# The late two thirds of a modulation vector: from TensorE products to POOL products and ScalarE row sums

## The chip, the cores and the metric

The kernel runs on one core of a Trainium2 chip. The metric is the device time of one execution in microseconds (us), the median of the runs shown. The core's engines are TensorE (PE in the profile: matrix products; PEld is its weight load), VectorE (DVE), ScalarE (ACT), GpSimd (POOL) and SyncE (SP), whose queue issues the transfers here. On-chip memory is SBUF, 128 partitions; products are accumulated in PSUM.

## The reference

One layer of an encoder on two sequences of 1024 tokens and 1024 channels, in fp32. Each sub-layer is scaled, shifted and gated by a vector of 6144 values that comes from the sequence's condition `c`:

```
mod = jnp.dot(jax.nn.silu(c), w_ada) + b_ada              # w_ada 1024 x 6144
shift1, scale1, gate1, shift2, scale2, gate2 = jnp.split(mod, 6)
h = rmsnorm(x, g_mix) * (1 + scale1) + shift1
q, k, v, g_sw, p, gate_a, gate_b = jnp.split(h @ w_in, ...)
ret = retention(rotary(q), rotary(k), v)                  # both directions, 8 heads, chunks of 128
branch_a = silu(g_sw) * groupnorm(ret);  branch_b = (multiscale_pool(p) @ w_pool_grp) * pool_scale
x = x + gate1 * ((sigmoid(gate_a) * branch_a + sigmoid(gate_b) * branch_b) @ w_out)
h2 = rmsnorm(x, g_ffn) * (1 + scale2) + shift2
y = rmsnorm(x + gate2 * (conv_gated_mlp(h2)), g_final)
```

shift1 and scale1, the first third of `mod`, are wanted before the first projection. The late two thirds, gate1 to gate2, are wanted only after the mixing of the first sequence.

## The kernel before

Every engine's program is written by hand, in the order in which it runs; semaphores order the engines against each other. Tokens lie along the free axis and channels on partitions (x^T). An fp32 product is made of three passes with operands of reduced width (fp32r): a weight tile `w_raw` is split by ScalarE (`split`, L1383) into its high part and by POOL (`remainder`, L1813: w_raw minus the high part) into its low part, both in `w_split`; TensorE then runs high x high, high x low and low x high.

The mixing sub-layer of a sequence is done in four **head pairs**, and each pair takes eleven weight blocks of 128 x 1024, numbered 0 to 10. Blocks 0 to 3 give queries, keys and values (Q/K/V, four PSUM slots Q0 to Q3, L1252), blocks 4 to 10 the **units** P, GS0, GA0, GB0, GS1, GA1, GB1 (L883): P is the input of the pooling branch; the swish gate GS and the merge gates GA and GB come once for each of the pair's two heads. `w_raw` has two buffers, so the load of a block waits until the block before the last one is split and its remainder taken; POOL's remainder i waits for ScalarE's split i.

Within a pair, from the last Q/K/V block on, each engine's program reads so:

- TensorE: units P and GS0; turns TQ and TK, which transpose the rotated queries and keys (L1118); state products (L1282); scores (L1293), which need the turned queries `qT` and keys `kT` in SBUF; then unit GA0, the outputs, GB0 and the second head.
- ScalarE: split 5 as soon as Q3 is filled, the copies of V, split 6, the copy of P to SBUF (`p_copied`), split 7 once the rotation is done, a tanh of GS0, the copy of kT, split 8, and so on to split 10 and splits 0, 1 of the next pair.
- VectorE: the rotation of Q and K by products with cosine and sine out of PSUM (L2370) and sums in SBUF (L2380, L2381); decayed keys (L2392); the pooling of P by four levels of growing distance (L2519), two edges (L2527) and a difference (L2530); the copy of the turned queries `qT` out of PSUM (L2540); the swish of GS0; states (L2419) and scores.
- POOL: remainder after remainder; in pair 2 of sequence 0 also four sums of each of four weight units (L1889 to L1894).

The modulation vector is made on TensorE. `silT` holds silu(c) of both sequences as columns of 32 (two used, the others 0). The first third comes in the start of the kernel. The second and last third ("late parts", `ADA_PARTS` 3) belong to pairs 0 and 1 of sequence 0: SP loads eight tiles `ada_late` of 128 x 2048 each (`late_tile`, a ring of 3), TensorE makes four products of 32 x 512 of each tile (`late_product`, L1139), tiles 0 to 3 inside unit P and 4 to 7 inside GS0, and VectorE copies the rows out and adds the bias (`copy_ada`, L2217; `add_bias`, L2237) after four transposes of TensorE (`ada_turn`, L1150), in its program between the pooling difference and the copy of `qT`:

```
in_p = {4 + k: functools.partial(late_product, where, k) for k in range(4)}        # PE, pairs 0 and 1
in_gs0 = {k: functools.partial(late_product, where, 4 + k) for k in range(4)}
in_gs0[6] = functools.partial(ada_turn, pr + 2)
```

The state products of these pairs wait for the bias (`mod_based`), and so do the loads of the output weights (`out_unit_load`) in pair 2, since they take the place of `ada_late`. x^T of sequence 0 is loaded once at the start into `xT[0]`; it is read by the first norm and again by the output product of the mixing (`update_x`: x + gate1 * product).

Of the kernel before, what the change touches and what calls it, by code (L numbers as in the profile page):

```python
# [21 lines left out]
ACT = mybir.ActivationFunctionType  # L22
ALU = mybir.AluOpType
# [49 lines left out]
ADA_PARTS = 3  # L73
ADA_SLOT = (0, 0, 3, 3)
LATE_RING = 3
# [129 lines left out]
def encoder_program(nc, x, xt, vec, conv, w_ada, w_in, decay_f, decay_b, w_pool, w_out, w_up, w_down, consts, y):  # L205
    ctx = ExitStack()
    with ctx:
# [108 lines left out]
        ada_late = [at(f"ada_late{n}", kib, [P, ADA_COLS]) for n, kib in enumerate((96, 104, 204))]  # L316
        ada_rows_late = at("ada_rows_late", 212, [P, HALF])
# [27 lines left out]
        late_used = sem("ada_late_used")  # L345
# [12 lines left out]
        xt_in = [tally(f"xt_in{k}", 0, first=16, swap=16) for k in range(KC)]  # L358
# [249 lines left out]
        def _(sp):  # L608
# [14 lines left out]
            def late_tile(part, k):  # L623

                n = (part - 1) * KC + k
                if n == 0:
                    sp.wait_ge(ada_used, 2 * KC)
                if n == 2:
                    sp.wait_ge(*hlo_done.at(("first", 0, 0), KC + 4))
                if n == KC:  # L630
                    sp.wait_ge(*merged_stored(0, 0))
                if n >= LATE_RING:
                    sp.wait_ge(late_used, n - LATE_RING + 1)
# [159 lines left out]
            for seq in range(N_SEQ):  # L793
# [78 lines left out]
        def _(pe):  # L872
# [260 lines left out]
            def ada_rows_product(part, k, tile):  # L1133

                for g in range(ADA_GROUPS):
# [3 lines left out]
                    ins = pe.matmul(ps[rows_g, ADA_SLOT[part], 0:n], silT[:, k, :],  # L1139
# [3 lines left out]
            def ada_turn(part):  # L1143
# [4 lines left out]
                rows_of = ada_rows_late if part >= 2 else ada_rows[:, part, :]  # L1148
                for j in range(rows_of.shape[1] // P):
# [4 lines left out]
            def late_product(where, k):  # L1154
# [3 lines left out]
                if k == 0:  # L1158
                    pe.wait_ge(*v_done.at(where, 3))
# [1585 lines left out]
```

## Time and profile before

| what | us |
|---|---|
| median of 3 runs (lowest, highest) | 2656.4 (2655.79, 2657.33) |
| the profiled execution's own time | 2654.68 |
| its span in the profile | 2652.9 |
| TensorE busy (share) | 2610.1 (98%) |
| VectorE busy | 1574.2 (59%) |
| POOL busy | 1259.5 (47%) |
| ScalarE busy | 987.5 (37%) |
| late products L1139 busy (64 products, two records each) | 17.0 |

"Busy" is time in which an instruction of that engine runs. The span is one profiled execution from its first instruction to its last; the device time is a little longer. A view by stretches gives busy time of every engine in a window of the span, with the granted clock of TensorE (PEclk, 1.00 is full speed). A timeline gives runs of like instructions with their start, and in brackets the idle time of the engine ahead of them and what ended it ("<-PE ps L1252": TensorE's instruction of line 1252, which writes `ps`).

### The profile page before, as it was taken

Reading aid. Unit: us, or ns where it says so; the run is one execution under the profiler, and the core shown is the slowest. Engines: PE = TensorE matmul, PEld = TensorE weight load, DVE = VectorE, ACT = ScalarE, POOL = GpSimd, SP = SyncE. Lnnn points to the kernel's source line nnn. Section 1 sums busy time; section 2 is a strip of 40 time slices with the busy share of each in tenths; the row PEclk is TensorE's granted clock in tenths of the full one; section 3 lists DMA queues with packets and bytes.
Section 4 is the critical chain, followed back from the end, with each engine's and each line's share of the span. In section 5 each row is a group of like instructions: output and inputs, shape, how many; then the busy total and the mean of one; then the engine's idle time right before and its main releaser. Section 6 shows DMA issues by size and latency. Waiting matters only on the chain.

```text
span 2652.9 us, 32272 instructions
## 1 busy us (share of the span) xinstructions
PE 2610.1 (98%) x12220; PEld 2130.9 (80%) x12220; DVE 1574.2 (59%) x2055; ACT 987.5 (37%) x1430; POOL 1259.5 (47%) x844
## 2 busy tenths in 40 slices
PE   7999999999999999999999999999999999999998
PEld 4787888888778888878878888888887788888886
DVE  3663657376796666675848273645768655556434
ACT  5111111114654545555621111111246555555443
POOL 1121244225467777755652212122363877775645
PEclk9999999999999999999999999999999999999998
DMA  8415133205225554497631212121251333325764
GB/s 329 152 33 204 48 117 112 86 28 161 79 92 167 168 169 136 167 340 243 187 133 41 77 32 76 42 81 53 75 152 31 105 119 103 97 98 176 214 194 147
DMA packets 296345, 335.76 MB, mean 127 GB/s; under 512 B 15872, under 2 KB 189312, under 8 KB 294144
## 3 DMA queue, kind: packets, MB, share of 16 engines
q1 hardware_dynamic: 293312, 323.22, 37.5%
q10 hardware_dynamic: 2880, 10.49, 1.1%
q8 instruction: 98, 1.61, 0.2%
q14 instruction: 55, 0.45, 0.1%
HBM read 258.15 MB, written 75.50 MB: 126 GB/s over the span
## 4 chain that ended last, share of the span: by engine, by line
PE 89%; DVE 4%; ACT 2%; issue 1%; DMA 1%; POOL 1%; SPq 1%; POOLq 0%; DVEq 0%; ACTq 0%
PE ps L914 26%; PE ps L883 23%; PE ps L1075 14%; PE ps L1252 12%; PE ps L970 5%; PE ps L1007 1%; PE ps L1307 1%; PE ps L1282 1%; PE ps L1306 1%; PE ps L1118 1%; PE ps L1319 1%; POOL y_sq L1832 1%; PE ps L1139 1%; PE ps L1293 1%; DVE sq L2059 0%
## 5 line engine op out<-in xcount | busy, mean ns | idle before, releaser
L1857 POOL TENSOR_TENSOR f_w<-f_ring,f_w 128x512 fp32r<-128x512 f32 x434 | 596.4, 1380 | 395.8 <-ACT f_w L1462 390.8
L914 PE MATMUL ps<-hc_hi,f_w 128*128 128x512 f32 x2240 | 690.5, 389 | 3.6 <-ACT u_act L1538 2.9
L1813 POOL TENSOR_TENSOR w_split<-w_raw,w_split 128x1024 fp32r<-128x1024 f32 x88 | 223.9, 2548 | 677.8 <-ACT w_split L1383 677.8
L883 PE MATMUL ps<-h_hi,w_split 128*128 128x512 f32 x1792 | 500.8, 394 | 0.0
L914 PEld LDWEIGHTS ps<-hc_hi,f_w 128*128 128x128 f32 x2240 | 420.0, 188 | 93.3 <-ACT u_act L1538 3.7
L914 PE MATMUL ps<-hc_lo,f_w 128*128 128x512 f32 x1120 | 435.7, 389 | 0.0
L1075 PE MATMUL ps<-act_ring,f_w 128*128 128x512 f32 x1848 | 421.3, 390 | 1.6 <-DVE act_ring L2173 1.6
L1075 PEld LDWEIGHTS ps<-act_ring,f_w 128*128 128x128 f32 x1848 | 346.7, 188 | 75.1 <-issue 2.7
L883 PEld LDWEIGHTS ps<-h_hi,w_split 128*128 128x128 f32 x1792 | 332.1, 188 | 83.7 <-issue 17.2
L1462 ACT ACTIVATE f_w<-f_ring 128x512 fp32r<-128x512 f32 x434 | 269.8, 623 | 246.1 <-POOL f_ring L1867 109.7
L1252 PE MATMUL ps<-w_split,h_hi 128*128 128x512 f32 x1024 | 321.4, 395 | 5.6 <-DVE h_lo L2046 5.6
L883 PE MATMUL ps<-h_lo,w_split 128*128 128x512 f32 x896 | 276.6, 390 | 0.0
L2173 DVE TENSOR_TENSOR act_ring<-f_ring,act_ring 128x512 fp32r<-128x512 f32 x154 | 143.6, 938 | 175.6 <-ACT act_ring L1516 175.4
L914 PEld LDWEIGHTS ps<-hc_lo,f_w 128*128 128x128 f32 x1120 | 210.3, 188 | 43.4
L1252 PEld LDWEIGHTS ps<-w_split,h_hi 128*128 128x128 f32 x1024 | 191.9, 189 | 52.6 <-issue 10.3
L1252 PE MATMUL ps<-w_split,h_lo 128*128 128x512 f32 x512 | 199.9, 391 | 0.0
L883 PEld LDWEIGHTS ps<-h_lo,w_split 128*128 128x128 f32 x896 | 168.2, 188 | 35.8
L1393 ACT ACTIVATE bufB<-ps 128x1024 f32<-128x1024 f32 x32 | 32.8, 1025 | 367.9 <-PE ps L883 367.9
L1516 ACT ACTIVATE act_ring<-f_ring 128x512 fp32r<-128x512 f32 x154 | 97.2, 631 | 169.4 <-PE ps L1075 154.4
L1383 ACT ACTIVATE w_split<-w_raw 128x1024 fp32r<-128x1024 f32 x88 | 92.1, 1054 | 170.7 <-PE ps L1252 129.1
L970 PE MATMUL ps<-out_ring,f_w 128*128 128x512 f32 x672 | 155.3, 392 | 0.0
L970 PEld LDWEIGHTS ps<-out_ring,f_w 128*128 128x128 f32 x672 | 126.0, 188 | 27.8 <-issue 1.9
(210 smaller groups left out, 3226.1 us busy)
## 6 DMA issues: line engine op xcount, KB each, us to landing
f_ring<-in_w_up SPq DMA_DIRECT2D x160, 256.0 KB, 3.2
f_ring<-gated_out SPq DMA_DIRECT2D x154, 256.0 KB, 3.0
w_raw<-in_w_in SPq DMA_DIRECT2D x56, 512.0 KB, 4.2
gated_out<-gated_up SPq DMA_DIRECT2D x44, 512.0 KB, 4.1
f_ring<-down_sums SPq DMA_DIRECT2D x88, 256.0 KB, 3.0
gated_out<-t_gated SPq DMA_DIRECT2D x22, 768.0 KB, 6.1
f_ring<-in_w_down SPq DMA_DIRECT2D x66, 256.0 KB, 3.3
ada_late<-in_w_ada SPq DMA_DIRECT2D x16, 1024.0 KB, 5.7
```

Source lines behind the costliest of these rows:

```text
L883: ins = pe.matmul(ps[:, slot, b * HALF:(b + 1) * HALF], w[:, w_slot, col:col + P], a[:, k, b * HALF:(b + 1) * HALF], start=first and n == ...
L914: ins = pe.matmul(ps_row[:, half_of(bank)], a[:, cols], b, start=i in (0, 1, 3) and k == 0 and n == 0, stop=k == KQ - 1 and n == 2, skip_g ...
L970: ins = pe.matmul(ps_row[:, half_of(bank)], a[:, j * P:(j + 1) * P], b, start=i in (0, 1, 3) and c == 0 and o == 0, stop=c == PAIRS - 1 an ...
L1075: ins = pe.matmul(ps_row[:, half_of(bank)], a[:, j * P:(j + 1) * P], b, start=i in (0, 1, 3) and c == 0 and p == 0, stop=c == CHUNK_PAIRS ...
L1252: ins = pe.matmul(ps[:, slot, (t % 2) * HALF:(t % 2 + 1) * HALF], a[:, k, t * P:(t + 1) * P], w[:, ws, col:col + HALF], start=k == 0 and n ...
L1383: act.activation(w_hi[:, BLOCKS[where[0]][i][1], :], w_raw[:, i % 2, :], ACT.Copy).then_inc(hi_done.sem, 1)
L1393: act.activation(dst[:, :], ps[:, slot, :], ACT.Tanh, scale=0.5).then_inc(t.sem, 1)
L1462: act.activation(piece_slot(q)[:, 0, :], piece_raw(q), ACT.Copy).then_inc(piece_hi.sem, 1)
L1516: act.activation(act_of(where[1], m)[0], ring_slot(UP_LOADS + 2 * m + 1), ACT.Copy).then_inc(a_hi.sem, 1)
L1813: pool.tensor_tensor(w_lo[:, ws, :], w_raw[:, i % 2, :], w_hi[:, ws, :].bitcast(F32), ALU.subtract).then_inc(lo_done.sem, 1)
L1857: pool.tensor_tensor(piece_slot(q)[:, 1, :], piece_raw(q), piece_slot(q)[:, 0, :].bitcast(F32), ALU.subtract).then_inc(piece_lo.sem, 1)
L2173: dve.tensor_tensor(low, ring_slot(UP_LOADS + 2 * m + 1), high.bitcast(F32), ALU.subtract).then_inc(a_lo.sem, 1)
```

## The change

The late 4096 columns of the product are made without TensorE. The host hands over their weights transposed (`w_late`, 4096 x 1024: output channels in rows) and `c` as two rows. 32 tiles of 128 output channels x 1024 inputs are loaded, one each at 32 of the places `LATE_SLOTS` (pair, block), behind the weight block of that place in SP's queue (`late_load`, ring of 4). For each tile POOL multiplies by silu(c) of sequence 0 into `late_prod` and by that of sequence 1 in place (`late_product`, L1903 and L1905), right behind the remainder of the same block; ScalarE sums each product along its row (`late_total`: Copy with scale 0.5 and `accum_out`) straight into a column of `modT`. silu(c) is first built on all partitions: `c_row` is broadcast to 128 partitions, ScalarE takes tanh(c/2) (128 x 2048), POOL adds 1 and multiplies by c. VectorE adds all bias at once in pair 3 (`late_part`, behind `gate_a(1)`). The late products and transposes of TensorE, VectorE's copies and bias in pairs 0 and 1, and the two waits for `mod_based` are gone. The new buffers lie where x^T of sequence 0 lies, so its eight tiles are loaded a second time in pair 3, at block 9, after the last row sum; the output product's update of x waits for them.

```diff
@@ constants
-ADA_PARTS = 3
-ADA_SLOT = (0, 0, 3, 3)
-LATE_RING = 3
+ADA_SLOT = 0
+LATE_TILES = 4 * D // P
+LATE_RING = 4
+LATE_SLOTS = [(0, i) for i in (5, 6, 7, 8, 10)] + [(pr, i) for pr in (1, 2) for i in (*range(9), 10)] + [(3, i) for i in range(7)]
@@ buffers
-        ada_late = [at(f"ada_late{n}", kib, [P, ADA_COLS]) for n, kib in enumerate((96, 104, 204))]
-        ada_rows_late = at("ada_rows_late", 212, [P, HALF])
+        silu_rows = at("silu_rows", 0, [P, N_SEQ, D])
+        late_rows = [at(f"late_rows{n}", 8 + 4 * n, [P, D]) for n in range(LATE_RING)]
+        late_prod = [at(f"late_prod{n}", 24 + 4 * n, [P, D]) for n in range(2)]
+        tanh_rows = at("tanh_rows", 24, [P, N_SEQ, D])
@@ SP
-            def late_tile(part, k):
...
-                sp.dma_start(ada_late[n % LATE_RING][:, :],
-                             w_ada_v[:, k, part * ADA_COLS:(part + 1) * ADA_COLS]).then_inc(ada_in[n % LATE_RING], 16)
+            def late_load(n):
+
                 if n >= LATE_RING:
+                    sp.wait_ge(late_sum, 2 * (n - LATE_RING) + 2)
+                sp.dma_start(late_rows[n % LATE_RING][:, :], w_late[n * P:(n + 1) * P, :]).then_inc(ada_in[n % LATE_RING], 16)
...
                 if u:
                     sp.wait_ge(unit_out, 16 * u)
-                else:
-                    sp.wait_ge(mod_based, 4)
...
-                        if seq == 0 and pr < ADA_PARTS - 1:
-                            for k in {3: (0, 1, 2), 6: (3, 4, 5), 7: (6, 7)}.get(i, ()):
-                                late_tile(pr + 1, k)
+                        if seq == 0 and pr == 0 and i == 3:
+                            sp.wait_ge(*hlo_done.at(("first", 0, 0), KC + 4))
+                            for s in range(N_SEQ):
+                                sp.dma_start(silu_rows[:, s, :], c_row[s, :].partition_broadcast(P)).then_inc(vec_in, 16)
+                        if seq == 0 and (pr, i) in LATE_SLOTS:
+                            late_load(LATE_SLOTS.index((pr, i)))
+                        if seq == 0 and pr == 3 and i == 9:
+                            sp.wait_ge(late_sum, 2 * LATE_TILES)
+                            for k in range(KC):
+                                sp.dma_start(xT[0][:, k, :], xt[k * P:(k + 1) * P, :]).then_inc(xt_in[k].sem, 16)
@@ TensorE
-            def late_product(where, k):
...
-                ada_rows_product(part + 1, k, ada_late[n % LATE_RING]).then_inc(late_used, 1)
...
-                        elif seq == 0 and pr < ADA_PARTS - 1:
-                            pe.wait_ge(mod_based, pr + 3)
...
-                    in_p, in_gs0 = {}, {}
-                    if seq == 0 and pr < ADA_PARTS - 1:
-                        in_p = {4 + k: functools.partial(late_product, where, k) for k in range(4)}
-                        in_gs0 = {k: functools.partial(late_product, where, 4 + k) for k in range(4)}
-                        in_gs0[6] = functools.partial(ada_turn, pr + 2)
                     pe.wait_ge(*v_done.at(where, 1))
-                    unit(where, 4, "P", in_p)
+                    unit(where, 4, "P")
                     pe.wait_ge(*v_done.at(where, 2))
-                    unit(where, 5, "GS0", in_gs0)
+                    unit(where, 5, "GS0")
@@ ScalarE
+            def late_total(where, i):
...
+                n = LATE_SLOTS.index((pr, i))
+                for s, of_seq in enumerate((late_prod[n % 2], late_rows[n % LATE_RING])):
+                    act.wait_ge(late_mul, 2 * n + s + 1)
+                    act.activation(of_seq[:, :], of_seq[:, :], ACT.Copy, scale=0.5,
+                                   accum_out=modT[:, s, 16 + n:17 + n]).then_inc(late_sum, 1)
...
                     act.wait_ge(*q_block.at(where, 2))
                     split(where, 4)
+                    late_total(where, 3)
+                    if seq == 0 and pr == 0:
+                        act.wait_ge(vec_in, 48)
+                        act.activation(tanh_rows[:, :, :], silu_rows[:, :, :], ACT.Tanh, scale=0.5).then_inc(sil_tanh, 1)
...
                     split(where, 6)
+                    late_total(where, 4)
                     evac(where, "P", state[:, PAD:PAD + S], p_copied)
+                    late_total(where, 5)
                     act.wait_ge(*rope_done.at(where, 4))
                     split(where, 7)
...
                     split(where, 8)
+                    late_total(where, 6)
...
                     split(where, 9)
+                    late_total(where, 7)
...
                     split(where, 10)
+                    late_total(where, 8)
...
                     tanh_half(where, "GA1", bufB, ta_done)
+                    late_total(where, 10)
@@ POOL
+            def late_product(where, i):
...
+                n = LATE_SLOTS.index((pr, i))
+                rows = late_rows[n % LATE_RING][:, :]
+                if n == 0:
+                    pool.wait_ge(sil_step, 5)
+                if n >= 2:
+                    pool.wait_ge(late_sum, 2 * (n - 2) + 1)
+                pool.wait_ge(ada_in[n % LATE_RING], 32 + 16 * (n // LATE_RING + 1))
+                pool.tensor_tensor(late_prod[n % 2][:, :], rows, silu_rows[:, 0, :], ALU.mult).then_inc(late_mul, 1)
+                pool.wait_ge(late_mul, 2 * n + 1)
+                pool.tensor_tensor(rows, rows, silu_rows[:, 1, :], ALU.mult).then_inc(late_mul, 1)
+
+            def silu_of_rows():
+
+                pool.wait_ge(sil_tanh, 2)
+                pool.tensor_scalar(tanh_rows[:, :, :], tanh_rows[:, :, :], 1.0, None, ALU.add).then_inc(sil_step, 1)
+                pool.wait_ge(sil_step, 4)
+                pool.tensor_tensor(silu_rows[:, :, :], silu_rows[:, :, :], tanh_rows[:, :, :], ALU.mult).then_inc(sil_step, 1)
...
+                        if seq == 0 and pr == 0 and i == 4:
+                            silu_of_rows()
+                        late_product(where, i)
...
                             remainder(("mix", seq, pr + 1), i)
+                            late_product(("mix", seq, pr + 1), i)
@@ VectorE
+                if where[0] == "out" and seq == 0 and n in (0, 3):
+                    dve.wait_ge(*xt_in[d].at(where, 16))
...
+            def late_part():
+
+                dve.wait_ge(late_sum, 2 * LATE_TILES)
+                dve.tensor_tensor(modT[:, :, 16:48], modT[:, :, 16:48],
+                                  vecT[:, R_BADA + 16:R_BADA + 48].unsqueeze(1).to_broadcast([P, N_SEQ, 32]),
+                                  ALU.add).then_inc(mod_based, 1)
+                dve.wait_ge(mod_based, 3)
+                take_gain(32, R_GFFN)
+                dve.wait_ge(mod_ready, 3)
...
-                    if seq == 0 and pr < ADA_PARTS - 1:
-                        copy_ada(pr + 2)
-                        add_bias(pr + 2)
-                        dve.wait_ge(mod_based, pr + 3)
-                        if pr == 1:
-                            take_gain(32, R_GFFN)
-                            dve.wait_ge(mod_ready, 3)
                     dve.wait_ge(*filled(where, "TQ"))
                     dve.tensor_copy(qT[:, :], ps[:, slot_of(where, "TQ"), :]).then_inc(qT_done.sem, 1)
...
                     gate_a(1)
+                    if seq == 0 and pr == PAIRS - 1:
+                        late_part()
```

**POOL, sequence 0, pair 1**, the remainders of blocks 5 to 8. A row of remainders of the kernel before covers several blocks; its row of ten runs from block 0 of this pair to block 9, the next is block 10. Before:

```order
L1817 TENSOR_TENSOR grs<-veps,mhalf 128x8
L1813 TENSOR_TENSOR w_split_70<-w_raw_69,w_split_70 128x1024 x10
L1817 TENSOR_TENSOR grs<-veps,mhalf 128x8
L1813 TENSOR_TENSOR w_split_70<-w_raw_69,w_split_70 128x1024
L1817 TENSOR_TENSOR grs<-veps,mhalf 128x8
```

After:

```order
L1819 TENSOR_TENSOR w_split_70<-w_raw_69,w_split_70 128x1024
L1903 TENSOR_TENSOR late_prod0_147<-late_rows2_145,silu_rows_142 128x1024
L1905 TENSOR_TENSOR late_rows2_145<-late_rows2_145,silu_rows_142 128x1024
L1819 TENSOR_TENSOR w_split_70<-w_raw_69,w_split_70 128x1024
L1903 TENSOR_TENSOR late_prod1_148<-late_rows3_146,silu_rows_142 128x1024
L1905 TENSOR_TENSOR late_rows3_146<-late_rows3_146,silu_rows_142 128x1024
L1819 TENSOR_TENSOR w_split_70<-w_raw_69,w_split_70 128x1024
L1903 TENSOR_TENSOR late_prod0_147<-late_rows0_143,silu_rows_142 128x1024
L1905 TENSOR_TENSOR late_rows0_143<-late_rows0_143,silu_rows_142 128x1024
L1819 TENSOR_TENSOR w_split_70<-w_raw_69,w_split_70 128x1024
L1903 TENSOR_TENSOR late_prod1_148<-late_rows1_144,silu_rows_142 128x1024
L1905 TENSOR_TENSOR late_rows1_144<-late_rows1_144,silu_rows_142 128x1024
```

Behind each of the four remainders of blocks 5 to 8 (L1819) now stand two products of the same size (L1903, L1905).

**VectorE, sequence 0, pair 1**, from the decayed keys to the copy of the turned queries. Before:

```order
L2392 TENSOR_SCALAR kdp0_58<-rot0_55,pairS 128x8x64 x2
L2513 MEMSET state_74 128x8 x2
L2519 SCALAR_TENSOR_TENSOR poolU_75<-state_74,pairS 128x1039
L2519 SCALAR_TENSOR_TENSOR poolU_75<-poolU_75,pairS 128x1037
L2519 SCALAR_TENSOR_TENSOR poolU_75<-poolU_75,pairS 128x1033
L2519 SCALAR_TENSOR_TENSOR poolU_75<-poolU_75,pairS 128x1025
L2527 TENSOR_TENSOR poolU_75<-poolU_75,pairS 128x8 x2
L2530 SCALAR_TENSOR_TENSOR poolU_75<-poolU_75,pairS,state_74 128x1024
L2217 COPY ada_rows_late_145<-ps 128x512
L2237 TENSOR_TENSOR modT<-ps,vecT 128x16 x2
L2243 SCALAR_TENSOR_TENSOR modT<-modT,vecT 128x2x8
L2540 COPY qT0_60<-ps 128x1024
```

After:

```order
L2425 TENSOR_SCALAR kdp0_58<-rot0_55,pairS 128x8x64 x2
L2546 MEMSET state_74 128x8 x2
L2552 SCALAR_TENSOR_TENSOR poolU_75<-state_74,pairS 128x1039
L2552 SCALAR_TENSOR_TENSOR poolU_75<-poolU_75,pairS 128x1037
L2552 SCALAR_TENSOR_TENSOR poolU_75<-poolU_75,pairS 128x1033
L2552 SCALAR_TENSOR_TENSOR poolU_75<-poolU_75,pairS 128x1025
L2560 TENSOR_TENSOR poolU_75<-poolU_75,pairS 128x8 x2
L2563 SCALAR_TENSOR_TENSOR poolU_75<-poolU_75,pairS,state_74 128x1024
L2566 COPY qT0_60<-ps 128x1024
```

The copy of the late rows, the bias and the gain (L2217, L2237, L2243) are gone from ahead of the query copy; the decayed keys, pooling levels, edges and difference stand as they did.

## Rows read from the trace of the kernel before

**Rows 1.** Work by stretches, pair 3: us, then busy us (instructions) of PE, PEld, DVE, ACT, POOL, PEclk, DMA share, GB/s.

```profile
480.00:620.00 140.00, 140.00 (x699) 116.91 (x698) 79.45 (x132) 25.74 (x34) 38.02 (x18) 1.00 0.25 78
```

**Rows 2.** Timeline of ScalarE, pair 3: start us, us, engine, line, operation, tiles, [idle before, releaser].

```profile
523.18 1.06 ACT L1383 ACTIVATE w_split<-w_raw 128x1024 fp32r<-128x1024 f32 x1 [2.10 <-PE ps L1252]
```

**Rows 3.** Timeline of TensorE, pair 3.

```profile
544.75 1.91 PE L1118 MATMUL ps<-cst,rot 128*128 128x128 f32 x16
...
548.37 2.06 PE L1293 MATMUL ps<-qT,kT 64*128 64x128 f32 x32
```

**Rows 4.** Timeline of VectorE, pair 3.

```profile
519.10 0.69 DVE L2370 TENSOR_TENSOR bufA<-ps,cst 128x512 f32<-128x512 f32 x1 [29.26 <-PE ps L1252]
...
527.28 0.42 DVE L2380 TENSOR_TENSOR rot<-bufA,bufB 128x256 f32<-128x256 f32 x1
...
536.46 5.96 DVE L2519 SCALAR_TENSOR_TENSOR poolU<-poolU,pairS 128x1037 f32<-128x1037 f32 x3
542.46 0.25 DVE L2527 TENSOR_TENSOR poolU<-poolU,pairS 128x8 f32<-128x8 f32 x2
...
545.82 1.23 DVE L2540 COPY qT<-ps 128x1024 f32<-128x1024 f32 x1 [1.79 <-PE ps L1118]
```

**Rows 5.** Groups by line, TensorE: shapes xcount | busy us, mean ns | idle before.

```profile
L1139 PE MATMUL ps<-ada_late,silT 128*32 128x512 f32 x128 | 17.0, 605 | 0.5 <-DMA ada_late<-in_w_ada 0.5
L1150 PE MATMUL ps<-cst,ada_rows_late 128*128 128x128 f32 x8 | 1.2, 271 | 0.0
```

**Rows 6.** Timeline of POOL: remainders 1 and 2 of pairs 1, 2 and 3.

```profile
189.68 5.74 POOL L1813 TENSOR_TENSOR w_split<-w_raw,w_split 128x1024 fp32r<-128x1024 f32 x2 [20.26 <-ACT w_split L1383]
...
340.30 5.75 POOL L1813 TENSOR_TENSOR w_split<-w_raw,w_split 128x1024 fp32r<-128x1024 f32 x2 [20.26 <-ACT w_split L1383]
...
480.01 5.75 POOL L1813 TENSOR_TENSOR w_split<-w_raw,w_split 128x1024 fp32r<-128x1024 f32 x2 [20.26 <-ACT w_split L1383]
```

**Rows 7.** Durations by line, ScalarE: ns lowest/median/highest, first and last start, shapes.

```profile
L1401 ACT ACTIVATE xin<-xin x8: 1039/1042/1056, 5.8 to 34.1; 128x1024 f32<-128x1024 f32 x8
L1401 ACT ACTIVATION_READ_ACCUMULATOR xin<-xin x8: 183/186/187, 6.7 to 35.0; 128x1 f32 x8
```

**Rows 8.** DMA issues: queue, count, KB each, median us from issue to landing.

```profile
w_raw<-in_w_in SPq DMA_DIRECT2D x56, 512.0 KB, 4.2
```

**Rows 9.** Durations by line, POOL and VectorE.

```profile
L1813 POOL TENSOR_TENSOR w_split<-w_raw,w_split x88: 2342/2420/3391, 16.9 to 1872.3; 128x1024 fp32r<-128x1024 f32 x88
L1850 POOL TENSOR_TENSOR xT<-xT,y_row x4: 1277/1294/1715, 2633.2 to 2636.9; 128x512 f32<-128x512 f32 x4
L2392 DVE TENSOR_SCALAR kdp<-rot,pairS x32: 473/486/2615, 89.8 to 1858.1; 128x512 f32<-128x512 f32 x32
L2519 DVE SCALAR_TENSOR_TENSOR poolU<-poolU,pairS x24: 1286/1297/3523, 100.9 to 1833.0; 128x1037 f32<-128x1037 f32 x8, 128x1033 f32<-128x1033 f32 x8, 128x1025 f32<-128x1025 f32 x8
```

**Rows 10.** Timeline of POOL and VectorE, pair 2, beside the sums of output weights.

```profile
388.56 1.36 POOL L1891 TENSOR_TENSOR out_unit<-out_unit 128x512 f32<-128x512 f32 x1
388.69 1.51 DVE L2380 TENSOR_TENSOR rot<-bufA,bufB 128x256 f32<-128x256 f32 x1
...
389.99 1.35 POOL L1893 TENSOR_TENSOR out_unit<-out_unit 128x512 f32<-128x512 f32 x1
390.12 1.51 DVE L2381 TENSOR_TENSOR rot<-bufA,bufB 128x256 f32<-128x256 f32 x1
```

**Rows 11.** Timeline of VectorE and POOL, pair 2, the state updates.

```profile
413.43 5.27 DVE L2419 SCALAR_TENSOR_TENSOR state<-state,pairS,ps 64x128 f32<-64x128 f32 x14
...
415.50 1.29 POOL L1893 TENSOR_TENSOR out_unit<-out_unit 128x512 f32<-128x512 f32 x1
```

**Rows 12.** TensorE's timeline, then work by stretches (columns as in the first group), at the start.

```profile
26.73 1.18 PE L1252 MATMUL ps<-w_split,h_hi 128*128 128x512 f32 x2 [2.90 <-DVE h_lo L2046]
...
26.00:30.20 4.20, 3.47 (x8) 2.81 (x9) 1.88 (x3) 2.87 (x4) 0.47 (x1) 0.59 1.07 409
30.20:40.00 9.80, 9.19 (x50) 6.22 (x49) 2.59 (x4) 6.45 (x12) 3.20 (x3) 1.00 1.04 405
```

More of the change, by code:

```diff
@@ L357, in encoder_program @@
         x_squared = tally("x_squared", 0, first=TT, swap=TT)
-        xt_in = [tally(f"xt_in{k}", 0, first=16, swap=16) for k in range(KC)]
+        xt_in = [tally(f"xt_in{k}", 0, first=16, out=16, swap=16) for k in range(KC)]
         sq_done = tally("sq_done", 0, mid=2 * KC)
@@ L1132, in _, with ada_rows_product @@
             first = ("first", 0, 0)
-            def ada_rows_product(part, k, tile):
+            def ada_rows_product(k, tile):
                 for g in range(ADA_GROUPS):
@@ L1147, in ada_turn @@
                     pe.wait_ge(mod_based, 1)
-                rows_of = ada_rows_late if part >= 2 else ada_rows[:, part, :]
-                for j in range(rows_of.shape[1] // P):
-                    ins = pe.transpose(ps[:, ADA_SLOT[part], HALF + j * P:HALF + (j + 1) * P],
-                                       rows_of[:, j * P:(j + 1) * P], ident)
+                for j in range(ADA_QUARTER // P):
+                    ins = pe.transpose(ps[:, ADA_SLOT, HALF + j * P:HALF + (j + 1) * P],
+                                       ada_rows[:, part, j * P:(j + 1) * P], ident)
                 ins.then_inc(ada_turned, 1)
-            def late_product(where, k):
-                part = where[2] + 1
-                n = (part - 1) * KC + k
-                if k == 0:
-                    pe.wait_ge(*v_done.at(where, 3))
-                pe.wait_ge(ada_in[n % LATE_RING], 32 + 16 * (n // LATE_RING + 1))
-                ada_rows_product(part + 1, k, ada_late[n % LATE_RING]).then_inc(late_used, 1)
             def early_product(half, k):
                 pe.wait_ge(ada_in[k], 16 * (half + 1))
-                ada_rows_product(half, k, ada[:, k, :]).then_inc(ada_used, 1)
+                ada_rows_product(k, ada[:, k, :]).then_inc(ada_used, 1)
             pe.wait_ge(sil_step, 3)
@@ L1393, in tanh_half @@
                 act.activation(dst[:, :], ps[:, slot, :], ACT.Tanh, scale=0.5).then_inc(t.sem, 1)
+            def late_total(where, i):
+                _, seq, pr = where
+                if seq or (pr, i) not in LATE_SLOTS:
+                    return
+                n = LATE_SLOTS.index((pr, i))
[3 more added lines that the diff above has]
+                                   accum_out=modT[:, s, 16 + n:17 + n]).then_inc(late_sum, 1)
             def square_x(where, t):
@@ L2210, in copy_ada @@
             def copy_ada(part):
[L2212 to L2217 removed]
+                dve.wait_ge(ada_used, KC * (part + 1))
@@ L2219, in add_bias @@
+                dve.tensor_copy(ada_rows[:, part, :], ps[:, ADA_SLOT, 0:ADA_QUARTER]).then_inc(ada_rows_set, 1)
             def add_bias(part):
                 dve.wait_ge(ada_turned, part + 1)
-                late = part >= 2
-                a = 16 * (part - 1) if late else 0
-                turned = ps[:, ADA_SLOT[part], HALF:HALF + (HALF if late else ADA_QUARTER)]
-                if late:
-                    turned = turned.rearrange("p (j g r) -> p g j r", g=ADA_GROUPS, r=ADA_TILE)
-                else:
-                    turned = turned.rearrange("p (j a b r) -> p a b j r", a=2, b=2, r=ADA_TILE)
+                turned = ps[:, ADA_SLOT, HALF:HALF + ADA_QUARTER]
@@ L2229, in columns @@
+                turned = turned.rearrange("p (j a b r) -> p a b j r", a=2, b=2, r=ADA_TILE)
                 def columns(vec):
-                    if late:
-                        return vec.rearrange("p (g j) -> p g j", j=4)
                     return vec.rearrange("p (a e b j) -> p e a b j", a=2, e=2, b=2)[:, part, :, :, :]
                 for s in range(N_SEQ):
-                    of_seq = turned[:, :, :, s] if late else turned[:, :, :, :, s]
-                    ins = dve.tensor_tensor(columns(modT[:, s, a:a + 16]), of_seq,
-                                            columns(vecT[:, R_BADA + a:R_BADA + a + 16]), ALU.add)
+                    ins = dve.tensor_tensor(columns(modT[:, s, 0:16]), turned[:, :, :, :, s],
+                                            columns(vecT[:, R_BADA:R_BADA + 16]), ALU.add)
```

30 lines of the change are left out of this document (12 added, 18 removed).

## The prediction

> **What bounds the kernel now.** Four views, in this order: the page, the work by stretches, the timeline, the groups by line. The page puts TensorE far ahead of all others, and the stretches say how far: through a whole head pair of sequence 0 TensorE is busy 140.00 of 140.00 us [rows 1]. So a TensorE instruction taken out here is worth its length, as long as nothing else becomes late. How near that is, the timeline shows. In pair 3 I count from F, the moment the last Q/K/V block is filled; ScalarE's split of block 5 is released then, so F = 523.2 [rows 2]. TensorE has done units P and GS0 and the turns by F + 25.2, when the scores start at 548.37 [rows 3]. They need the turned queries, which VectorE copies at 545.82 to 547.05 [rows 4], F + 23.9. The margin is **1.3 us**. VectorE comes to that copy through a chain in its program order: rotation sums, decayed keys, four pooling levels, two edges and the pooling difference, all on operands in SBUF.
>
> **What is removed.** 64 products of 512 columns (two records each in the trace) and 8 turns, all on TensorE. By busy time the groups are 17.0 and 1.2 us [rows 5], 18.2 in all, the lower bound. The upper comes from whole pairs: POOL's remainders 1 and 2 of a pair stand at 189.68, 340.30 and 480.01 [rows 6], so pair 1, with one late part, lasts 150.62 us and pair 2, without, 139.71. The difference, 10.91, holds everything that the part costs; pair 0 has the other part. I take 2 x 10.91 = **21.8 us** gained: a pair without it already runs with TensorE full.
>
> **What is added, and is free.** ScalarE gets 64 row sums of 1.04 + 0.19 us [rows 7], 79 us; a full pair has 20 of them, 25 us, on an engine that is busy 25.74 of 140 there [rows 1]. In a full pair the sums of slot 4 fall before P is filled (F + 10.8, half of the 21.6 us that P and GS0 take from F to 544.75 [rows 3]); those of slot 5 put split 7 at about F + 14, and POOL reaches remainder 7 only later (below): nothing. The weights are as many bytes as before. x again is eight loads of 512 KB; at 4.2 us each [rows 8], one after another, 34 us from about F + 28, where the last sum is ready. The load of block 10 stands behind them and lands by F + 66; its unit comes behind six units, 65 us, and the small products between, and the DMA share there is 0.25 [rows 1]: nothing. If that cover failed, unit GB1 would wait those few us once. The bias and gain instructions of VectorE are a few small ones beside GB1: nothing.
>
> **What is added, and is not.** POOL gets 64 products of 128x1024. Its subtraction of that size takes 2.34 at least and 2.42 in the median; its product of half the size took 1.29 [rows 9], as a subtraction does [rows 10]. I take 2.4 us; lower bound 2.34, upper 2.5, the median and the 0.07 that lies between two of POOL's own [rows 10]. The order puts two behind each remainder, so between F and remainder 8 POOL has twelve such instructions in a row where it had four.
>
> What they do to VectorE, pair 2 shows in small, where POOL has four sums of weights of its own in a row. The rotation sum needs 0.42 us alone [rows 4]; beside them every one takes 1.51, and each ends just behind one of POOL's (POOL 388.56 to 389.91, VectorE 388.69 to 390.20, POOL 389.99 to 391.34, VectorE 390.12 to 391.63) [rows 10]. The two engines take turns, a whole instruction each. The same in pair 3: beside one remainder the three later pooling levels take 5.96 and not 3.9 [rows 4, 9]. Instructions that read PSUM and one SBUF tile are spared: fourteen state updates took 5.27 us beside POOL's sums [rows 11]. The Trainium skill, page "SBUF — State Buffer", section "Who interferes with whom", says that a VectorE instruction with two SBUF inputs, or a tensor_scalar in a two-port mode, and a GpSimd instruction that reads SBUF shut each other out for a whole instruction; these rows agree. By the page and by the rows alike a turn costs a whole instruction, and the sum below is the same.
>
> So the chain up to the query copy gets one POOL instruction between each two of its own, as long as POOL has any. From F: remainder 5 starts at +1.2 (behind the split of 1.06 [rows 2]). The chain's thirteen instructions left by then take 4 x 0.42 + 2 x 0.48 + 5 x 1.30 + 0.25 = 9.4 us (keys 0.48, levels and difference 1.30 [rows 9], the pair of edges 0.25 [rows 4]), the copy 1.2.
> - Pair 1: remainders 5 to 8 and eight products, 12 x 2.4 = 28.8. Copy done at F + 1.2 + 28.8 + 9.4 + 1.2 = 40.6; TensorE, there at 25.2, waits 15.4 us.
> - Pair 0: the same twelve: 15.4. The two silu instructions of twice the width stand ahead of remainder 5; by width a product of 4.8 us and one of 2.4 to 4.8, up to 3 us more, kept for the upper end.
> - Pair 2: remainders 5 to 7, six products, and the four weight sums at 1.3: 26.8. Copy at 38.6, wait 13.4.
> - Pair 3: slots end at 6, so remainders 5 to 7, four products, and remainder 8, whose split falls about F + 25: 19.2. Copy at 31.0, wait 5.8.
>
> Behind the copy POOL is empty until remainder 9, and VectorE's states and scores, 9 us, are done within unit GA0. Earlier in a pair VectorE also takes turns with POOL (merging, decay tables) but then has 29.26 us idle [rows 4]. Together **50.0 us**.
>
> An idle TensorE comes back slow. It idles 2.90 us up to 26.73; the stretch to 30.20 has a mean granted clock of 0.59, the next 1.00 [rows 12]. With two levels, 1.2 and 2.4 GHz, 0.59 of 4.2 us is 3.4 us at the lower one, 1.7 lost. Four waits: **6.9 us**; between none and this.
>
> Sum against the profiled execution: 2654.7 - 21.8 + 50.0 + 6.9 = 2689.8. The median of the runs, 2656.4, is 1.7 above that execution; I say **2690** for the median. The bounds: 41 turns at 2.34 take off 2.5 and no clock loss 6.9, 2680; 18.2 gained adds 3.6, 41 turns at 2.5 add 4.1 and silu 3, 2701.
>
> **Rivals.**
> - *The gain stays whole (faster).* If POOL's products do not hold VectorE at this place, the copy keeps its 1.3 us and TensorE stays full: 2656.4 - 21.8 = 2635. It decides at the copy: it must be done by F + 25.2. For it: TensorE is the full engine, and POOL and ScalarE have room. The Trainium skill, page "Perfetto Trace Analysis", section "Identifying the Most-Contended Engine", says to take care of the busiest engine first, and by that rule alone it would come out so. Against it: the turns in [rows 10].
> - *VectorE gets several instructions per turn.* The four rotation sums and the short ones then slip through together and only about half the turns are paid: 25 us and 5 of clock, 2656.4 - 21.8 + 30 = 2665. For it: in pair 3 sums did run in a row while POOL had nothing waiting. Against: none did while it had.
> - *ScalarE is held too.* Its row sums wait for POOL in program order ahead of splits and copies; if POOL runs a product pair (4.8) later than I count, P's copy or the turned keys are late in three pairs: 14 us more, 2704. For it: P's copy stands between two such sums. Against: slot 5's products are done at F + 9.2, before P is filled.
>
> **How the numbers follow.** Forecast 0.72 (own range 2676 to 2705), whole gain 0.12, several per turn 0.10, ScalarE held 0.06. About 0.2%, 5 us, is what a measurement here can tell from no change. The whole gain is faster: 0.12. Of the second rival half lies within 0.2%: 0.05. The rest is slower: 0.83. The range 2660 to 2708 takes in the forecast with its bounds and some us of turns counted wrongly on either side, and the two slower rivals; it leaves out the whole gain, 0.12, and the tails, together under 0.2.
>
> **What would show it.** In the profile after: no late products in P and GS0; rotation sums of 2.8 us and pooling levels of 3.7 in a row in pairs 0 to 2; the query copy near F + 40; TensorE idle 13 to 15 us ahead of the scores of pairs 0, 1 and 2, released by VectorE's copy, and about 6 in pair 3; granted clock at half just behind. I am wrong if the scores start within 3 us of F + 25 in the full pairs, or if TensorE's idle time stands elsewhere, before a weight block or a ScalarE copy.

## The result, and the profile after

The changed kernel took **2677.26 us** (median of 5 runs, 2676.34 to 2680.15) beside 2656.22 for the kernel before on the same chip: ratio 1.0085, 95% interval 1.0074 to 1.0096, so 21.0 us slower. The forecast was 2690 in a range of 2660 to 2708, slower. The profiled execution (2680.11 us) is 2.9 above that median. Its span is 25.4 us longer than that of the kernel before; 21.5 of them lie in the four changed pairs, which are compared below. The stretch from the first Q/K/V product of sequence 1 to the end, in which nothing is changed, takes 4.3 of the others: it is 1311.4 us long in this execution, and 1306.8 to 1309.6 in the profile of every other kernel shown here, four of which have the same POOL products or wider ones. These 4.3 us are not put down to the change.

The page of the kernel after, its span and busy times:

```profile
span 2678.3 us, 32248 instructions
...
PE 2600.5 (97%) x12084; PEld 2139.6 (80%) x12084; DVE 1661.6 (62%) x2050; ACT 1056.7 (39%) x1559; POOL 1437.4 (54%) x910
```

TensorE has less work than before (2600.5 us of busy time and not 2610.1, part of it at half clock), and the kernel is longer. Where it stands still, the view of waits shows: for TensorE, 50 to 700 us, by the line that waited and what it waited for (us in all, times, longest).

```profile
PE ps L1280 <- DVE qT L2566: 34.5, 4, 14.5
PE ps L1241 <- DVE h_lo L2079: 1.7, 1, 1.7
```

The second row was there before (1.8 us). The first is new, and it is the one place that the prediction named: the scores wait for VectorE's copy of the turned queries, four times, once in each pair of sequence 0. TensorE's timeline, the scores of pairs 0 to 3, where [rows 3] shows a start without idle time:

```profile
122.06 3.78 PE L1280 MATMUL ps<-qT,kT 64*128 64x128 f32 x32 [14.54 <-DVE qT L2566]
...
275.64 3.79 PE L1280 MATMUL ps<-qT,kT 64*128 64x128 f32 x32 [11.50 <-DVE qT L2566]
...
424.80 3.78 PE L1280 MATMUL ps<-qT,kT 64*128 64x128 f32 x32 [7.04 <-DVE qT L2566]
...
568.85 2.06 PE L1280 MATMUL ps<-qT,kT 64*128 64x128 f32 x32 [1.45 <-DVE qT L2566]
```

The first three also take 3.8 us where pair 3's take 2.06: the clock. A pair has two parts that can be measured in either trace: from F (the end of the last Q/K/V product) to the first score, and from there to the next pair's first Q/K/V product (for pair 3, to that of sequence 1).

| pair | F to scores, before | after | scores to next, before | after |
|---|---|---|---|---|
| 0 | 35.63 | 39.84 | 70.40 | 72.66 |
| 1 | 36.10 | 36.79 | 70.40 | 72.70 |
| 2 | 25.23 | 32.33 | 70.35 | 73.18 |
| 3 | 25.23 | 26.74 | 797.38 | 798.02 |
| sum | 122.19 | 135.70 | 1008.53 | 1016.56 |

A pair with nothing to add and nothing to wait for takes 25.23. So the products taken out gave 10.40 + 10.87 = 21.3 us, the new waits cost 34.8, and 8.0 come on top behind them: together 21.5 us lost, which accounts for the 21.0 between the medians.

Why the copy is late, the timelines of VectorE and POOL show in pair 1 (F = 238.85). VectorE, the chain that stands in [rows 4] with 0.42 us for a rotation sum and 5.96 for three levels:

```profile
250.40 5.06 DVE L2425 TENSOR_SCALAR kdp<-rot,pairS 128x512 f32<-128x512 f32 x2
...
255.61 3.20 DVE L2552 SCALAR_TENSOR_TENSOR poolU<-state,pairS 128x1039 f32<-128x1039 f32 x1
258.85 9.91 DVE L2552 SCALAR_TENSOR_TENSOR poolU<-poolU,pairS 128x1037 f32<-128x1037 f32 x3
268.80 2.26 DVE L2560 TENSOR_TENSOR poolU<-poolU,pairS 128x8 f32<-128x8 f32 x2
271.10 3.36 DVE L2563 SCALAR_TENSOR_TENSOR poolU<-poolU,pairS,state 128x1024 f32<-128x1024 f32 x1
274.38 1.21 DVE L2566 COPY qT<-ps 128x1024 f32<-128x1024 f32 x1
```

POOL in the same stretch, a row for each instruction:

```profile
247.51 2.57 POOL L1819 TENSOR_TENSOR w_split<-w_raw,w_split 128x1024 fp32r<-128x1024 f32 x1
250.04 2.59 POOL L1903 TENSOR_TENSOR late_prod<-late_rows,silu_rows 128x1024 f32<-128x1024 f32 x1
252.71 2.46 POOL L1905 TENSOR_TENSOR late_rows<-late_rows,silu_rows 128x1024 f32<-128x1024 f32 x1
255.14 2.58 POOL L1819 TENSOR_TENSOR w_split<-w_raw,w_split 128x1024 fp32r<-128x1024 f32 x1
257.68 3.38 POOL L1903 TENSOR_TENSOR late_prod<-late_rows,silu_rows 128x1024 f32<-128x1024 f32 x1
261.14 3.24 POOL L1905 TENSOR_TENSOR late_rows<-late_rows,silu_rows 128x1024 f32<-128x1024 f32 x1
264.44 3.23 POOL L1819 TENSOR_TENSOR w_split<-w_raw,w_split 128x1024 fp32r<-128x1024 f32 x1
267.64 3.32 POOL L1903 TENSOR_TENSOR late_prod<-late_rows,silu_rows 128x1024 f32<-128x1024 f32 x1
271.04 2.34 POOL L1905 TENSOR_TENSOR late_rows<-late_rows,silu_rows 128x1024 f32<-128x1024 f32 x1
```

Each VectorE instruction of the chain stands between two of POOL's, and the durations of both hold the wait for the other: a decayed key of 0.48 us takes 2.53, and a level of 1.30 takes 3.3. Only the two edges of 8 columns pass together: the first takes 2.18 with its wait, the second follows at once with 0.15. The copy itself, which reads PSUM, takes 1.21 as ever. One turn, from a POOL start to the next, is 2.54 us beside the last rotation sum and the two keys (247.51 to 255.14, three turns) and 3.34 beside the levels (257.68 to 271.04, four).

### The profile page after: what moved, and what is told of

Its sections match the earlier page's. It is cut to its first block, busy times and chain, and to the rows that moved or that the text cites. A ratio compares the mean times of both kernels' runs of the same rounds, so it can differ in the third digit from the quotient of the medians.

```text
span 2678.3 us, 32248 instructions
## 1 busy us (share of the span) xinstructions
PE 2600.5 (97%) x12084; PEld 2139.6 (80%) x12084; DVE 1661.6 (62%) x2050; ACT 1056.7 (39%) x1559; POOL 1437.4 (54%) x910
## 4 chain that ended last, share of the span: by engine, by line
PE 85%; DVE 9%; ACT 2%; issue 2%; POOL 1%; DMA 1%; SPq 0%; DVEq 0%; POOLq 0%; ACTq 0%
PE ps L915 27%; PE ps L884 20%; PE ps L1076 14%; PE ps L1241 12%; PE ps L971 5%; DVE poolU L2552 2%; PE ps L1294 1%; PE ps L1293 1%; PE ps L1306 1%; PE ps L1008 1%; DVE rot L2414 1%; PE ps L1269 1%; PE ps L1280 1%; PE ps L1119 1%; DVE rot L2413 1%
## 5 line engine op out<-in xcount | busy, mean ns | idle before, releaser
L1819 POOL TENSOR_TENSOR w_split<-w_raw,w_split 128x1024 fp32r<-128x1024 f32 x88 | 223.7, 2544 | 508.6 <-ACT w_split L1365 508.5
```

Of the source, the lines that this page charges most:

```text
L1819: pool.tensor_tensor(w_lo[:, ws, :], w_raw[:, i % 2, :], w_hi[:, ws, :].bitcast(F32), ALU.subtract).then_inc(lo_done.sem, 1)
```

## The experiments

Theory: POOL's products lie between F and the query copy, take turns with VectorE's chain there, and make TensorE wait at the scores; the loss behind each wait is TensorE's clock. Rivals: ScalarE's row sums, a sharing of access in proportion to bytes, a price by the number of turns wherever they are, and lateness of VectorE and ScalarE after the copy. The diffs show the lines that matter; "..." stands where lines of an edit are left out.

**Is it POOL's products, or ScalarE's sums?** Two runs, each with one of them left out.

```diff
...
-                pool.tensor_tensor(late_prod[n % 2][:, :], rows, silu_rows[:, 0, :], ALU.mult).then_inc(late_mul, 1)
+                pool.sem_inc(late_mul, 1)
                 pool.wait_ge(late_mul, 2 * n + 1)
-                pool.tensor_tensor(rows, rows, silu_rows[:, 1, :], ALU.mult).then_inc(late_mul, 1)
+                pool.sem_inc(late_mul, 1)
```

> POOL's 64 products are left out (the row sums are taken of the bare weights, so the late part of the modulation vector is wrong); loads, the two silu instructions, row sums and waits stay. Theory (POOL's products hold VectorE's chain by turns): the query copy comes back to F + 23.9 in pairs 1 to 3, TensorE waits nowhere ahead of the scores, and the whole gain of 21.3 us shows: 2635 us, at most 3 more for the silu in pair 0. Rival (ScalarE's 64 row sums, which are still there, make the copy of P or of the keys late): 2670 or more.

Measured: 2634.08 us, 0.9921 of before (0.9906 to 0.9936). F to scores is 25.23 us in all four pairs, also in pair 0, where the two silu instructions stay, and scores to next is 70.35 or 70.36 in pairs 0 to 2.

```diff
...
-                for s, of_seq in enumerate((late_prod[n % 2], late_rows[n % LATE_RING])):
-                    act.wait_ge(late_mul, 2 * n + s + 1)
-                    act.activation(of_seq[:, :], of_seq[:, :], ACT.Copy, scale=0.5,
-                                   accum_out=modT[:, s, 16 + n:17 + n]).then_inc(late_sum, 1)
...
```

> ScalarE's 64 row sums are left out (the late columns are set to 0 in their place); POOL's products stay where they are, and what waited for a sum waits for the product. Theory (turns of POOL and VectorE): nothing changes at the scores, 2677 us within 3. Rival (ScalarE held by the sums): the copies of P and of the keys come earlier and most of the 34.5 us of TensorE's waits goes, 2645 or less.

Measured: 2674.79 us, 1.0073 (1.0058 to 1.0088). TensorE's wait stays as it was:

```profile
PE ps L1280 <- DVE qT L2564: 34.4, 4, 14.5
```

So the products make the whole loss, and the sums, 79 us of ScalarE, none of the wait. The rival on ScalarE is out.

**Is a turn an instruction, or a share of bytes?** Each product in two or in four pieces, the same bytes in the same place:

```diff
...
-                pool.tensor_tensor(late_prod[n % 2][:, :], rows, silu_rows[:, 0, :], ALU.mult).then_inc(late_mul, 1)
+                for q in range(4):
+                    cut = slice(q * D // 4, (q + 1) * D // 4)
+                    pool.tensor_tensor(late_prod[n % 2][:, cut], rows[:, cut], silu_rows[:, 0, cut], ALU.mult).then_inc(late_mul, 1)
...
```

(the second product likewise, and the counts of the waits times four; in the other run two).

> Each product of POOL is cut in two of 128x512, the same bytes in the same place. Theory (a turn is one instruction, whatever its length): VectorE's thirteen instructions meet turns of about 1.3 us where they met 2.4, so that in pair 1 the query copy ends near F + 27 to 30 and not F + 36.7; TensorE waits 2 to 5 us there instead of 11.6, in all 10 to 15 and not 34.5; with less clock loss, 2648 to 2660 us. Rival (the two engines share the access to SBUF in proportion to what each moves): the bytes are the same, 2677 us or, with POOL's extra instructions, more.

> Each product of POOL is cut in four of 128x256, the same bytes in the same place. Theory (a turn is one instruction): most turns cost about 0.7 us, the remainders' still 2.4; the copy in pair 1 ends at F + 24 to 27, TensorE waits 0 to 2 us there and 0 to 6 in all pairs: 2636 to 2646 us. Rival (shares in proportion to bytes): 2677 us or more, since POOL has 192 instructions more.

Measured: halves 2649.8 us, 0.998 (0.997 to 0.9989). TensorE waits 9.8 us for the copy, just under the 10 expected; 7.0 of them are pair 0's, where the second silu instruction and the remainders are as long as before, and in pair 1 it is 1.6, with the copy done at F + 26.9 (expected 2 to 5, and F + 27 to 30). A wait of 1.2 us for VectorE's `kdp` (L2466), later in pair 2, is new. Quarters **2635.6 us**, 0.9925 (0.9908 to 0.9941), 0.4 below the range expected, and among TensorE's waits none for the copy is listed. F to scores with quarters is 25.35, 25.23, 25.39 and 25.23. VectorE and POOL of the run with quarters, pair 1 (F = 223.04):

```profile
235.03 1.75 DVE L2556 SCALAR_TENSOR_TENSOR poolU<-state,pairS 128x1039 f32<-128x1039 f32 x1 [3.66 <-ACT state L1370]
236.81 5.03 DVE L2556 SCALAR_TENSOR_TENSOR poolU<-poolU,pairS 128x1037 f32<-128x1037 f32 x3
...
245.72 1.22 DVE L2570 COPY qT<-ps 128x1024 f32<-128x1024 f32 x1 [1.39 <-PE ps L1119]
```

```profile
235.64 6.80 POOL L1905 TENSOR_TENSOR late_prod<-late_rows,silu_rows 128x256 f32<-128x256 f32 x4
242.51 3.79 POOL L1909 TENSOR_TENSOR late_rows<-late_rows,silu_rows 128x256 f32<-128x256 f32 x4
```

Three levels take 5.03 us where they took 9.91, each beside one quarter of a product, and VectorE now waits for TensorE's turn (1.39 us) and no longer TensorE for VectorE. POOL has 192 instructions more and does all of its work. The rival that counts bytes is out: the bytes did not change, the wait went from 34.5 to 9.8 to nothing. This version beats both kernels with the same result.

The opposite, one product of twice the width for both sequences:

```diff
...
+                pool.tensor_tensor(late_prod[n % 2][:, :, :], rows.unsqueeze(1).to_broadcast([P, N_SEQ, D]),
+                                   silu_rows[:, :, :], ALU.mult).then_inc(late_mul, 1)
```

> POOL's two products of a tile become one of 128x2048, half as many instructions for the same bytes (two weight buffers in place of four, so that the loads come later). Theory (a turn lasts as long as POOL's instruction, less an overlap of some 0.3 us): a little more loss, since there are fewer overlaps: the copy in pair 1 ends at F + 37 to 39, 2677 to 2684 us. Rival (each change of turn has a price of its own, and it is their number that counts): 6 us and more gained, 2670 or less.

Measured: 2686.31 us, 1.0116 (1.0101 to 1.0131), 2 us above what was expected; it is slower than with two products, so the number of turns is not what counts. In pair 1 the copy ends at F + 37.4, inside the expectation. The excess is pair 2, where F to scores is 40.99 us and not 32.33. VectorE there:

```profile
411.36 14.28 DVE L2551 SCALAR_TENSOR_TENSOR poolU<-poolU,pairS 128x1037 f32<-128x1037 f32 x3
425.68 2.26 DVE L2559 TENSOR_TENSOR poolU<-poolU,pairS 128x8 f32<-128x8 f32 x2
427.98 5.41 DVE L2562 SCALAR_TENSOR_TENSOR poolU<-poolU,pairS,state 128x1024 f32<-128x1024 f32 x1
```

A level that meets a product of double width takes 5.5 us with its wait (the first of these three, 411.36 to 416.88), one that meets a remainder 3.3. The chain is late enough for remainder 8 (from 424.52) and its product (from 427.80), which come behind the copy in the changed kernel, to fall into it.

**Does the place count?** Only the products behind blocks 5 to 8 left out, 14 tiles of 32:

```diff
...
+                if 5 <= i <= 8:
+                    if n:
+                        pool.wait_ge(late_mul, 2 * n)
+                    pool.sem_inc(late_mul, 1)
+                    pool.wait_ge(late_mul, 2 * n + 1)
+                    pool.sem_inc(late_mul, 1)
+                    return
```

> POOL's products of the 14 tiles that come behind the remainders of blocks 5 to 8 are left out (their sums are taken of the bare weights, so these columns are wrong); the 36 products behind the other blocks stay. Theory (products cost something only between F and the query copy): TensorE waits nowhere ahead of the scores, 2635 us, up to 3 more for silu in pair 0. Rival (the turns cost by their number, wherever they are): 36 of 64 products keep some half of the loss, 2655 or more.

Measured: 2636.3 us, 0.9929 (0.9912 to 0.9946), F to scores 25.23 in all pairs. The 36 products that stay cost nothing that can be told (2634.08 without any, and the two intervals overlap); the 28 left out made the loss.

**Does the work fit elsewhere?** VectorE does it alone, in one instruction for product and sum, where it idles 29.26 us ahead of the rotation [rows 4] and some 9.5 us twice in the second half of a pair. It makes silu(c) too, and the weights go through five buffers:

```diff
...
+                    for s in range(N_SEQ):
+                        if n or s:
+                            dve.wait_ge(late_sum, 2 * n + s)
+                        dve.scalar_tensor_tensor(late_prod[:, :], late_rows[n % LATE_RING][:, :], 0.5, silu_rows[:, s, :],
+                                                 ALU.mult, ALU.mult,
+                                                 accum_out=modT[:, s, 16 + n:17 + n]).then_inc(late_sum, 1)
...
```

> POOL and ScalarE do none of it: VectorE multiplies and sums in one instruction (64 of 128x1024, and one for silu), in its idle stretches: ahead of the rotation in pairs 1 to 3, and ahead of the two gate products of the second head in pairs 0 to 2. Theory (only POOL's turns between F and the query copy made the loss): TensorE waits nowhere, 2635 us, up to 5 more where a stretch is overrun. Rival (any instruction more on SBUF delays something on the path): 2645 or more.

Measured: **2635.08 us**, 0.9927 (0.9912 to 0.9942); F to scores is 25.23 in every pair, and scores to next 70.35 or 70.36 in pairs 0 to 2. The durations by line of its new instruction (lowest/median/highest ns):

```profile
L2232 DVE SCALAR_TENSOR_TENSOR late_prod<-late_rows,silu_rows x64: 1212/1225/3365, 161.4 to 494.5; 128x1024 f32<-128x1024 f32 x64
L2232 DVE DVE_READ_ACCUMULATOR late_prod<-late_rows,silu_rows x64: 75/82/85, 162.6 to 495.7; 128x1 f32 x64
```

1.31 us do what cost 2.4 on POOL and 1.23 on ScalarE. The highest, 3.37, met a remainder of POOL, and nobody waited for it. Against the quarters this is the same time within what these runs tell; the whole gain of the change is there in either.

**What are the 8.0 us behind the waits?** TensorE was kept at work while it waited, by state products made again with the same result. The first try:

```diff
-                        for t in range(TT):
+                        again = (13, 10, 6, 1)[pr] if seq == 0 and h == 0 else 0
+                        for t in list(range(TT)) * (1 + again):
```

> The changed kernel, with TensorE kept at work while it waits: the state products of the first head are made 13, 10, 6 and 1 times more in pairs 0 to 3 of sequence 0 (12.6, 9.7, 5.8 and 1.0 us, with the same result each time). The query copy is as late as before, so F to scores stays at 39.8, 36.8, 32.3 and 26.7 us. Theory (what comes on top behind each wait, 8.0 us in all four pairs, is TensorE's clock): the clock stays at 1.00 or nearly, scores to the next pair go back to 70.4 us, and 5 to 8 us are gained: 2669 to 2672. Rival (the 8 us are VectorE and ScalarE, late after the copy): no gain, 2677.

Measured: 2688.28 us, 1.0124 (1.0107 to 1.0141), a miss in its size: a repetition takes 1.8 us and not 0.97, since each of its eight products has two records, so TensorE came to the scores up to 8.7 us after the copy. Scores to next is 70.36 in pairs 0 to 2, but with a copy so far ahead that says nothing against the rival. Cut to fit, with `(8, 6, 3, 0)`:

> As the run before with TensorE kept at work, but with a repetition counted at the 1.8 us that it took there: 8, 6, 3 and 0 more in pairs 0 to 3 (14.4, 10.8, 5.4 us), so that the scores start when the query copy is done and no later. Theory (clock): F to scores as in the changed kernel (39.8, 36.8, 32.3, 26.7 us within 0.4), scores to the next pair 70.4 to 70.8 in pairs 0 to 2 and not 72.7 to 73.2, 6 to 7.4 us gained: 2670 to 2671 us. Rival (VectorE and ScalarE are late after the copy): scores to the next pair stays at 72.7 to 73.2, 2677.

Measured: 2672.48 us (2668.43 to 2674.56), 1.0063 (1.0048 to 1.0078). F to scores is 39.52, 36.82, 32.35 and 26.75 us, as in the changed kernel, and in pairs 1 and 2 the scores start 0.06 us behind the copy (in pair 0 the copy is done 2.0 us ahead of them, so pairs 1 and 2 decide); scores to next is 70.36, 70.36 and 70.74 in pairs 0 to 2. So 7.1 of the 7.4 us that these three stretches had lost came back. The median shows 4.8 us less than the changed kernel's, 1.2 short of the 6 expected, and the two intervals overlap (1.0048 to 1.0078, 1.0074 to 1.0096). The stretches are the firm reading. Work by stretches, the first 4 us of pair 1's scores and the 4 behind, after and with the filling (columns as in [rows 1]):

```profile
275.60:279.60 4.00, 3.96 (x33) 3.73 (x34) 3.80 (x5) 0.00 (x0) 0.00 (x0) 0.50 0.00 0
279.60:283.60 4.00, 4.00 (x16) 3.26 (x17) 3.67 (x11) 0.00 (x0) 0.00 (x0) 0.87 0.00 0
```

```profile
274.10:278.10 4.00, 3.98 (x41) 3.52 (x42) 3.79 (x6) 0.00 (x0) 0.00 (x0) 1.00 0.00 0
278.10:282.10 4.00, 4.00 (x19) 3.33 (x18) 3.68 (x11) 0.00 (x0) 0.00 (x0) 1.00 0.00 0
```

TensorE is busy in both, at a granted clock of 0.50 and 0.87 or of 1.00. VectorE and ScalarE have the same work in both. So the 7.1 us that came back are the clock. Of the rest this is not shown. As to the 0.6 us of pair 3, behind its wait of 1.45 us the granted clock of the changed kernel stays at 1.00, and its stretch of some 797 us is 796.96 to 799.89 long in the runs in which the scores of pair 3 wait for nothing.

```profile
568.85:572.85 4.00, 4.00 (x41) 3.53 (x42) 3.82 (x5) 0.85 (x2) 1.22 (x1) 1.00 0.53 163
```

## Why the prediction came out as it did

- **The place and the mechanism held.** The only new wait of TensorE is at the scores, released by the query copy; VectorE's chain alternates with POOL's instructions one by one (the two edges count as one); the runs without products, with halves and quarters, and without those behind blocks 5 to 8 show that these products, in this place and by the length of one instruction, make it.
- **The gain** was put at 21.8 us and came to 21.3 by the stretches; the run without products shows it whole, 20.5 us below the kernel before on its chip.
- **The waits were put at 50.0 us and came to 34.8.** The term that was mis-sized is the price of a turn: I added POOL's 2.4 us and all of VectorE's instruction, 2.85 beside keys and 3.70 beside levels. The rows of pair 1 show 2.54 and 3.34, so that some 0.33 us of each turn overlap. With eleven such turns that is 3.6 us a pair: pair 1 came to 11.6 and not 15.4. The waits alone were put 15.2 us too high, and the forecast came out 12.7 too high. The Trainium skill, page "SBUF — State Buffer", section "Who interferes with whom", has the shared ports held for the whole instruction; the alternation agrees with it, but a turn as measured here is a third of a microsecond shorter than the two instructions together.
- **Pair 0** looks right (14.6 for 15.4) for two errors that cancel. The second silu instruction lay across F and put remainder 5 at 85.94, F + 3.7 and not F + 1.2, the 2.5 us that I had kept for the upper end only; the overlap took 3.6 back. POOL's rows there:

```profile
81.21 4.77 POOL L1912 TENSOR_TENSOR silu_rows<-silu_rows,tanh_rows 128x2048 f32<-128x2048 f32 x1
85.94 2.59 POOL L1819 TENSOR_TENSOR w_split<-w_raw,w_split 128x1024 fp32r<-128x1024 f32 x1
```

- **Pairs 2 and 3** came to 7.1 and 1.5, not 13.4 and 5.8: besides the overlap, each had one POOL instruction counted in that fell behind the chain, since the chain was faster than I had it. In pair 2 it is the last product (422.61 to 425.83, beside the copy). In pair 3 it is remainder 8: ScalarE's split, which ends at 567.63, releases it, and the pooling difference ends at 567.67:

```profile
558.40 2.58 POOL L1819 TENSOR_TENSOR w_split<-w_raw,w_split 128x1024 fp32r<-128x1024 f32 x1
567.70 2.36 POOL L1819 TENSOR_TENSOR w_split<-w_raw,w_split 128x1024 fp32r<-128x1024 f32 x1 [6.73 <-ACT w_split L1365]
```

- **The clock** was put at 6.9 us, 1.7 for each wait alike and no more, and came to 7.1 to 7.4: 2.3, 2.3 and 2.4 to 2.8 behind the three long waits, and nothing that shows behind the one of 1.45 us. The price taken from the kernel's start was too small for the long waits and too large for the short one; the two errors nearly cancel in the sum.
- **The sum** of 2689.8 stands against the profiled execution; for the median, 1.7 above it, it makes 2691.5 and not 2690. Nothing hangs on it.
- **What was called free was free**: no wait of TensorE stands at a weight block, a ScalarE copy or the second load of x, and the runs without sums and without the products behind blocks 5 to 8 show the sums and the products outside the stretch at no cost that can be told from nothing.
- **The rivals.** The whole gain did not come, but for the reason given, not for one that removing work from TensorE could not pay: with the same work in shorter instructions (2635.6) or on another engine (2635.1) it comes to the microsecond that this rival had (2635). Of several VectorE instructions in one turn the chain shows only the two edges of 8 columns, 0.25 us of work; each rotation sum, key and level had a turn to itself while POOL had work waiting. The second edge of pair 1, right behind the first and ahead of POOL's next start at 271.04:

```profile
270.91 0.15 DVE L2560 TENSOR_TENSOR poolU<-poolU,pairS 128x8 f32<-128x8 f32 x1
```

ScalarE was not held: without its sums the waits are 34.4 us and with them 34.5.

## What to carry to other kernels

Moving work to an idle engine is free where the instructions that it runs beside don't share an access with it, or where those have time to spare, as beside the 36 products that cost nothing here. So look at what the engine on the other side of that access does next in the chain of the busiest one, and at the margin there (1.3 us here, against twelve turns of 2.5 to 3.3). Where two engines take turns by whole instructions, the length of one instruction sets what the other waits; cutting the less urgent work into short ones hands the urgent chain its turns earlier, and costs only the fixed part of each (a quarter took 0.73 us by itself, a whole product 2.4).

## What the hardware showed beyond what was expected

- POOL and VectorE overlap by about 0.33 us in each turn (2.54 and 3.34 us measured, 2.85 and 3.70 by addition), with quarters too: a level of 1.30 us beside a quarter of 0.73 gives turns of 1.69 us.
- After waits of 7 to 15 us TensorE ran some 5 us or more at the lower of its two levels (0.50 over 4.0 us and 0.87 over the next 4.0 in pair 1), 2.3 to 2.8 us lost; at the kernel's start, after 2.90 us of idle, it was 3.4 us [rows 12]; after 1.45 us in pair 3 the clock stayed at 1.00.
- VectorE's product with an accumulated sum takes 1.22 + 0.08 us for 128x1024, about the 1.30 of a pooling level of 128x1037 without a sum.
